# An expert stage with passes of 192 rows, 30 further blocks fed by tables, and rows gathered by token

## The diff under test

- An expert's own pass takes 192 rows. Pairs numbered 192 and above go to blocks of 128 rows, up to 30 of them, each of one expert. Each block is computed behind the pass numbered two higher, whether it holds pairs or not.
- The router scatters token numbers (4 bytes) to a table `Tv` instead of rows; normed rows are stored in order (`H2`) and gathered by token number before each pass. Tables made at the start of the expert stage say which expert and which rows each block has.
- A block's weights are gathered in f32 to `stage` (a block without an expert has all its indices out of bounds, and such rows are skipped), and ScalarE and VectorE cast them to bf16 in six parts.
- 16 experts (the odd ones) are cast in DRAM during the dense stage, 16 are cast by their load; 3 weight slots, 3 row buffers, 2 result buffers.
- The combine has 6 gather buffers for each of the two rows; for every second token tile ScalarE and GpSimd apply the last scale and gain instead of VectorE. `x1` is loaded at the end of the expert stage, since its place is that of `stage`.

```diff
-CAP = 256
+CAP = 192
+NOV = 30
-NPRE = 10
-NSLOT = 4
+NSLOT = 3
+NXB = 3
+NG = 6
-PRE_EXPERTS = [n for n in range(NE) if n % 3 == 2][:NPRE]
+PRE_EXPERTS = [n for n in range(NE) if n % 2 == 1]
@@ SyncE @@
-        for n in range(NE):
-            e.dma_start(out=Xs[n * CAP:(n + 1) * CAP, :].rearrange("(p a) (b c) -> p (a b) c", a=2, c=512), in_=zsrc).then_inc(d_z, 16)
...
+        e.dma_start(out=Tv.rearrange("(p a c) o -> p a (c o)", a=2, c=256), in_=zt[:].bitcast(I32)[:, None, :].to_broadcast([128, 2, 256])).then_inc(d_z, 16)
...
+        for i in range(NE):
...
+            if i == NE - 1:
+
+                e.wait_ge(s_cA, 3 * NOV)
+                e.wait_ge(s_cV, 3 * NOV)
+                for t in range(12):
                     e.dma_start(out=x1[:, t, :], in_=x1d[t * 128:(t + 1) * 128, :]).then_inc(d_x1l, 16)
...
+            e.dma_start(out=Ys[i * CAP:(i + 1) * CAP, :].rearrange("(r p) d -> p r d", p=RP), in_=Yo[:, i % 2]).then_inc(d_ys[i % 2], 16)
+            if i + NSLOT in PRE_EXPERTS:
+                e.wait_ge(s_eP, EUSE[("D3", i)] + 1)
+                plain_weights(e, i + NSLOT)
@@ GpSimd @@
-                        e.indirect_dma_start(out=Xs, out_offset=bass.IndirectOffsetOnAxis(ap=di[:, tt:tt + 1], axis=0), in_=h2b[:, t, :], in_offset=None, bounds_check=NE * CAP + 127, oob_is_err=False).then_inc(d_sc[2 * t + w], 16)
+                        e.indirect_dma_start(out=Tv, out_offset=bass.IndirectOffsetOnAxis(ap=dv[:, w, tt:tt + 1], axis=0), in_=tokid[:, tt:tt + 1], in_offset=None).then_inc(d_sc[2 * t + w], 16)
...
+        def more_weights_in(o):
+
+            e.wait_ge(s_Td, Td.at(0, "W0"))
+            if o:
+                e.wait_ge(s_cA, 3 * o)
+                e.wait_ge(s_cV, 3 * o)
+            e.indirect_dma_start(out=stage, out_offset=None, in_=w_exp, in_offset=bass.IndirectOffsetOnAxis(ap=widx[:, o:o + 1], axis=0), bounds_check=NE * 128 - 1, oob_is_err=False).then_inc(d_st, 16)
...
+        for i in range(NE):
+            if i + 4 < NE:
+                rows_in(i + 4)
+            if i + NSLOT in CAST_EXPERTS:
+                e.wait_ge(s_eP, EUSE[("D3", i)] + 1)
+                casting_weights(e, i + NSLOT)
+            if i >= 1 and i + 1 < NOV:
+                more_rows_in(i + 1)
+            if 1 <= i < NOV:
+                more_weights_in(i)
@@ TensorE @@
+        for i in range(NE):
+            o = i - 2
...
+            gate_up(i)
+            if o >= 0:
+                more_gate_up(o)
+            if i + 1 < NE:
+                turn(i + 1)
+            down(i)
+            if o >= 0:
+                more_hturn(o)
+            if 0 <= o + 1 < NOV:
+                more_turn(o + 1)
+            if o >= 0:
+                more_down(o)
@@ ScalarE (VectorE alike, with the other halves) @@
+        def cast_part(o, c, lo, hi):
+
+            e.wait_ge(d_st, 16 * (o + 1))
+            e.copy(out=wov[:, 4096 * c + lo:4096 * c + hi], in_=stage[:, 4096 * c + lo:4096 * c + hi]).then_inc(s_cA, 1)
...
+            if i + 1 < NE:
+                rows_turned(i + 1)
+            if 0 <= o + 1 < NOV:
+                cast_part(o + 1, 0, 0, 2048)
+            result(i, 0)
+            if 0 <= o + 1 < NOV:
+                cast_part(o + 1, 0, 2048, 4096)
+            result(i, 2)
```

More of the change, by code:

```diff
@@ L18 @@
 FF = 512
-CAP = 256
+CAP = 192
 RP = CAP // 2
-DUMP = NE * CAP
+NOV = 30
 EPS = 1e-6
@@ L117, with expert_uses @@
 SHARED_BANKS = (0, 1, 2, 7)
[L120 to L137, removed]
-PRE_EXPERTS = [n for n in range(NE) if n % 3 == 2][:NPRE]
[L139 to L150, removed]
+CAST_FROM = 24
+CAST_EVERY = 11
+PRE_EXPERTS = [n for n in range(NE) if n % 2 == 1]
+CAST_EXPERTS = [n for n in range(NE) if n % 2 == 0]
+LOADS = {n: sum(1 for m in range(n + 1) if m % NSLOT == n % NSLOT and m % 2 == n % 2) for n in range(NE)}
+def expert_uses():
+    uses = [("T0", 0, "a"), ("T1", 0, "v")]
+    for i in range(NE):
+        o = i - 2
+        if 0 <= o < NOV:
+            uses += [("OG", o, "a"), ("OU", o, "v")]
+        if i + 1 < NE:
+            uses += [("T0", i + 1, "a"), ("T1", i + 1, "v")]
+        uses += [("D0", i, "a"), ("D1", i, "v"), ("D2", i, "a"), ("D3", i, "v")]
+        if 0 <= o < NOV:
+            uses += [("OH", o, "v")]
+        if 0 <= o + 1 < NOV:
+            uses += [("OT", o + 1, "a")]
+        if 0 <= o < NOV:
+            uses += [("OD0", o, "a"), ("OD1", o, "v")]
+    return uses
+EXP_USES = expert_uses()
+EUSE = {(n, i): k for k, (n, i, g) in enumerate(EXP_USES)}
+EDONE = [(g, sum(1 for u in EXP_USES[:k + 1] if u[2] == g)) for k, (n, i, g) in enumerate(EXP_USES)]
 def build():
@@ L368, in build, with matrices @@
+    def matrices(w):
+        return w[:, 0:4096].rearrange("p (k f) -> p k f", f=FF), w[:, 4096:8192].rearrange("p (k f) -> p k f", f=FF), w[:, 8192:12288].rearrange("p (k f) -> p k f", f=D)
+    wgt = [matrices(w) for w in wslot]
+    xw = sb(ex, "xw", [128, 18 * 1024], F32)
+    stage = xw[:, 0:12288]
+    wov = xw[:, 12288:18432].bitcast(BF16)
+    wgo = matrices(wov)
+    x1 = a3(xw[:, 0:NT * D], D)
+    xb = sb(ex, "xb", [RP, NXB, 2, D], BF16)
+    xo = sb(ex, "xo", [128, 2, D], BF16)
     xbT = sb(ex, "xbT", [128, 2, 8, CAP], BF16)
+    xoT = sb(ex, "xoT", [128, 8, 128], BF16)
@@ new lines, in plain_weights, with casting_weights @@
+    def plain_weights(e, m):
+        s = m % NSLOT
+        e.wait_ge(d_pre[m], 48)
+        for c, hw in enumerate((h_wg, h_wu, h_wd)):
+            e.dma_start(out=wslot[s][:, 4096 * c:4096 * c + 4096], in_=Wb[m * 128:(m + 1) * 128, 4096 * c:4096 * c + 4096]).then_inc(hw[s], 16)
+    def casting_weights(e, m):
+        s = m % NSLOT
+        for c, dw in enumerate((d_wg, d_wu, d_wd)):
+            e.dma_start(out=wslot[s][:, 4096 * c:4096 * c + 4096].rearrange("p (a c) -> p a c", a=2), in_=w_exp[m * 128:(m + 1) * 128, 4096 * c:4096 * c + 4096].rearrange("p (a c) -> p a c", a=2)).then_inc(dw[s], 16)
@@ L409, in sp_program @@
                     e.dma_start(out=x1d[(2 * b + t) * 128:(2 * b + t + 1) * 128, :], in_=xt[:, t, :]).then_inc(d_x1s[t], 16)
+            elif st == "D" and n == "T01":
+                for t in range(2):
+                    e.wait_ge(s_Dd, Dd.at(b, "H%d" % t))
+                    e.dma_start(out=H2[(2 * b + t) * 128:(2 * b + t + 1) * 128, :], in_=h2b[:, t, :]).then_inc(d_h2[t], 16)
             elif st == "D" and n == "RK" and b + 1 < NB:
@@ L498, in pool_program @@
             v += 4
-        e.wait_ge(s_kp, 31)
-        npre, nfill = 0, 0
+        e.wait_ge(s_kp, 34)
+        ncast, nstep = 0, 0
         for st, b, n in PLAN:
             par = b % 2
[L504 to L512, removed]
+            nstep += 1
+            if nstep > CAST_FROM and (nstep - CAST_FROM) % CAST_EVERY == 0 and ncast < 3 * len(PRE_EXPERTS):
+                cast_weights(e, ncast)
+                ncast += 1
             if st == "A":
@@ L601, in pool_program @@
[L601 to L611 removed]
+            e.wait_ge(d_h2[t], 16 * NB)
@@ new lines, in rows_in, with more_rows_in @@
+        def rows_in(n):
+            e.wait_ge(s_Td, Td.at(0, "IS"))
+            if n >= NXB:
+                e.wait_ge(s_eP, EUSE[("T1", n - NXB)] + 1)
+            for r in range(2):
+                e.indirect_dma_start(out=xb[:, n % NXB, r, :], out_offset=None, in_=H2, in_offset=bass.IndirectOffsetOnAxis(ap=tidx[0:RP, 32 * r + n:32 * r + n + 1], axis=0)).then_inc(d_xb[n % NXB], 16)
+        def more_rows_in(o):
+            e.wait_ge(s_Td, Td.at(0, "IO"))
+            if o >= 2:
+                e.wait_ge(s_eP, EUSE[("OT", o - 2)] + 1)
+            e.indirect_dma_start(out=xo[:, o % 2, :], out_offset=None, in_=H2, in_offset=bass.IndirectOffsetOnAxis(ap=tidx[:, 64 + o:65 + o], axis=0)).then_inc(d_xo[o % 2], 16)
@@ new lines, in pool_program @@
+        e.memset(fss[:], 0.0).then_inc(s_fz, 1)
+        for i in range(2):
+            e.wait_ge(d_ys[i], 16 * (NE // 2))
+            e.wait_ge(d_yo[i], 16 * (NOV // 2))
+        e.wait_ge(s_Td, Td.at(0, "Y2"))
+        for t in range(NT + 3):
+            if t < NT:
+                sl = t % NG
+                if t >= NG:
+                    e.wait_ge(s_cv, 2 * (t - NG) + 1)
+                e.indirect_dma_start(out=G1[:, sl, :], out_offset=None, in_=Ys, in_offset=bass.IndirectOffsetOnAxis(ap=yidx[:, 0, t:t + 1], axis=0)).then_inc(d_g1[sl], 16)
+                if t >= NG:
+                    e.wait_ge(s_cv, 2 * (t - NG) + 2)
+                e.indirect_dma_start(out=G2[:, sl, :], out_offset=None, in_=Ys, in_offset=bass.IndirectOffsetOnAxis(ap=yidx[:, 1, t:t + 1], axis=0)).then_inc(d_g2[sl], 16)
+            if t >= 3 and t % 2 == 0:
+                u = t - 3
+                e.wait_ge(s_cs, u // 2 + 1)
+                e.wait_ge(d_g3, 16)
+                e.tensor_tensor(out=x1[:, u, :], in0=x1[:, u, :], in1=g3bc[:], op=ALU.mult).then_inc(s_cp, 1)
@@ new lines, in pe_program, with bank, turn @@
+        e.matmul(ps(3, 32, 160), lhsT=nb_b[:], rhs=ustr_b[0:32, 0:32], start=True, stop=False)
```

(153 more changed lines are left out.)

449 lines of the change are left out of this document (245 added, 204 removed).

## What the kernel has to compute

```python
# per layer: x = x + mixer(rms_norm(x)) @ w_out       (dense stage: projection, convolution, gated delta rule)
#            x = x + hier_moe(rms_norm(x)); then a final rms_norm
def hier_moe(h, router_group_w, router_expert_w, w_gate, w_up, w_down):
    group_idx = jnp.argmax(group_logits, axis=-1)                       # top 1 of 4 groups
    ...
    top_p, top_local = lax.top_k(jax.nn.softmax(exp_logits, axis=-1), TOP_K)   # top 2 of 8 experts in it
    gate = group_prob * top_p / jnp.sum(top_p, axis=-1, keepdims=True)
    ...
    a = xblk @ w_gate[e]; b = xblk @ w_up[e]        # 1024 -> 512
    y = (jax.nn.silu(a) * b) @ w_down[e]            # 512 -> 1024
    # out[token] += y * gate, whatever the number of tokens of an expert
```

## Where the time went without the edit

| what | before |
|---|---|
| time, median of 3 | 1802.03 us (1798.04 to 1811.95) |
| the profiled execution: time, span | 1802.53 us, 1800.9 us |
| spans of the 8 cores | 1773.9 to 1800.9 us |
| PE, PEld, DVE, ACT, POOL busy | 57%, 39%, 36%, 30%, 14% |
| DMA queues of GpSimd and of SyncE, share of 16 engines | 40.3% and 20.4% |
| DMA moved | 254.10 MB in 61856 packets |

### One profiled run, no edit

How to read it: one execution, slowest core, us unless ns; L and a number is a source line. 1 busy time by engine, 2 the same in 40 slices (tenths; PEclk the granted TensorE clock), 3 DMA queues, 4 the chain that set the end, 5 groups by cost and what they waited for, 6 DMA issues and landing times.

```text
span 1800.9 us, 26404 instructions; the slowest of 8 cores (1773.9 to 1800.9 us)
## 1 busy us (share of the span) xinstructions
PE 1018.8 (57%) x9168; PEld 696.1 (39%) x9168; DVE 650.2 (36%) x1384; ACT 537.5 (30%) x1012; POOL 253.0 (14%) x407
## 2 busy tenths in 40 slices
PE   0718586484873847838655436646646656656500
PEld 0506354262551634616433324434534434434300
DVE  0506365373564644646444201101111111111265
ACT  0514545254352543534523101101111111111222
POOL 4111111312103021030120100000000000000142
PEclk9958687695875968859676668878878878878855
DMA  9980252543535335234361599899889889889354
GB/s 179 246 256 2 47 94 49 116 73 94 95 48 117 72 94 87 57 94 107 67 142 62 127 216 221 178 238 196 195 242 187 193 225 201 193 223 180 103 171 158
DMA packets 61856, 254.10 MB, mean 141 GB/s; under 512 B 7392, under 2 KB 24416, under 8 KB 47456
## 3 DMA queue, kind: packets, MB, share of 16 engines
q0 software_dynamic: 18800, 126.91, 40.3%
q1 hardware_dynamic: 42928, 125.51, 20.4%
HBM read 303.26 MB, written 90.70 MB: 219 GB/s over the span
## 4 chain that ended last, share of the span: by engine, by line
PE 32%; DMA 23%; DVE 14%; issue 11%; ACT 11%; SPq 6%; POOL 1%; DVEq 1%; ACTq 0%; POOLq 0%
DMA xb<-Xs_scr 10%; DMA Ys_scr<-Yo 10%; PE psum L663 7%; PE psum L880 6%; SPq L397 6%; PE psum L863 4%; PE psum L816 3%; PE psum L870 3%; DVE hT L1199 2%; PE psum L853 2%; DMA Xs_scr<-h2b,d2i 2%; DVE x L1424 1%; DVE x L1421 1%; DVE St L1297 1%; ACT fjunk L1147 1%
## 5 line engine op out<-in xcount | busy, mean ns | idle before, releaser
L663 PE MATMUL psum<-hT,win 128*128 128x256 bf16 x1792 | 250.6, 302 | 1.9 <-issue 1.9
L663 PEld LDWEIGHTS psum<-hT,win 128*128 128x128 bf16 x1792 | 184.9, 108 | 42.0 <-issue 2.7
L853 PE MATMUL psum<-ident_b,xb 128*128 128x128 bf16 x512 | 45.9, 261 | 231.0 <-DMA xb<-Xs_scr 125.5
L880 PE MATMUL psum<-wd,hmid 128*128 128x512 bf16 x512 | 128.4, 408 | 32.7 <-DVE hmid L1406 27.1
L863 PE MATMUL psum<-xbT,wg 128*128 128x256 bf16 x1024 | 129.3, 289 | 18.8 <-DVE xbT L1402 18.8
L853 PEld LDWEIGHTS psum<-ident_b,xb 128*128 128x128 bf16 x512 | 40.8, 119 | 238.7 <-issue 236.9
L1406 DVE TENSOR_TENSOR hmid<-sil,psum 128x1024 bf16<-128x1024 f32 x32 | 39.1, 1222 | 235.5 <-PE psum L870 235.5
L863 PEld LDWEIGHTS psum<-xbT,wg 128*128 128x128 bf16 x1024 | 104.9, 103 | 42.9 <-issue 21.6
L1413 DVE CAST Yo<-psum 128x512 bf16<-128x512 f32 x64 | 43.6, 691 | 209.5 <-DMA Ys_scr<-Yo 131.5
L1180 DVE SCALAR_TENSOR_TENSOR acc<-raw,dcw_s,acc 128x256 f32<-128x256 f32 x288 | 118.0, 481 | 2.8 <-ACT acc L992 2.4
L870 PE MATMUL psum<-xbT,wu 128*128 128x256 bf16 x1024 | 117.0, 273 | 0.0
(11 more groups left out here) (266 smaller groups left out, 1764.1 us busy)
## 6 DMA issues: line engine op xcount, KB each, us to landing
wg<-w_gate POOLq DMA_DIRECT2D x22, 1024.0 KB, 15.0
wu<-w_up POOLq DMA_DIRECT2D x22, 1024.0 KB, 21.9
wd<-w_down POOLq DMA_DIRECT2D x22, 1024.0 KB, 28.4
Xs_scr<-zt SPq DMA_DIRECT2D x32, 512.0 KB, 7.8
xb<-Xs_scr SPq DMA_DIRECT2D x32, 512.0 KB, 18.9
Ys_scr<-Yo SPq DMA_DIRECT2D x32, 512.0 KB, 10.6
Wb_scr<-w_gate POOLq DMA_DIRECT2D x10, 1024.0 KB, 10.7
Wb_scr<-w_up POOLq DMA_DIRECT2D x10, 1024.0 KB, 10.9
```

The source lines that it names most:

```text
L663: mm = e.matmul(ps(bk, TB, TB * j), lhsT=win[:, i0 + j, kc, :], rhs=hT[:, kc, :], start=(kc == 0), stop=(kc == 7))
L853: mm = e.transpose(tb[:, kc * RP:(kc + 1) * RP], xb[:, par, r, kc * 128:(kc + 1) * 128], ident_b[0:RP, 0:RP])
L880: mm = e.matmul(ps(4 + v % 4, 512, 0, 0, RP), lhsT=hmid[:, par, fc, r * RP:(r + 1) * RP], rhs=wgt[s][2][:, fc, dh * 512:(dh + 1) * 512], s ...
```

## On the chip

Change in run time: +6.7%.

The kernel after takes 1925.01 us (median of 4, 1919.95 to 1966.07) beside 1800.89 us before: a ratio of 1.0666, 95% interval 1.0611 to 1.0722. It is slower by 124 us, and the time lies above the range of the prediction. The ratio leaves out the run at 1966.07 us, in which one half of the cores had a lower clock than the other; without it the median is 1920.67 us, 120 us more than before.

What follows compares the result with a forecast made beforehand. The prediction took the pass over the experts to be bound by DMA. Its terms (zeros, end, token table, passes) summed as 1802 - 45 - 20 + 15 + 80 = 1832 us, range 1730 to 1905.

Steps and rivals of the forecast that it cites:

- The pass over the experts: Expert stage: the mean pass was to be 24.3 us, 2.5 above before, with every second pass at 28 us.
- The term of +80 us: Expert stage: time added by the longer mean pass, 2.5 us a pass over 32 passes, 80 us in all.
- The 20 us: Expert stage: length of a pass without stalls, with TensorE's work per pass going from 12.8 to 17 us.
- the credits beside the passes: Outside the expert passes: 45 us less for zeros, 20 less at the end, 15 more for the token table.
- the sum of 1832: Whole kernel: the predicted time in us, 1802 - 45 - 20 + 15 + 80.
- the credit of 45: Start of the kernel: 45 us less because 16.8 MB of zeros are no longer written in the first 120 us.
- Zeros: Start of the kernel: leaving out the writing of 16.8 MB of zeros was to save 45 us.
- Tables: Before the first gather of the expert stage: reading the token table back was to add 15 us.
- The end: End of the kernel, 101 us: six buffers and the last product shared out were to save 20 us.
- The way to the other side: Expert stage: empty gathers pass the casting loads or find them landed, all passes take 20 us, time near 1700 us.

## Afterwards

### Why the prediction was wrong

**The main cause.** The kernel became slower because the 30 further blocks, all empty here, still run, and cost 216 us: with them left out the kernel takes 1709 us and not 1925. All but 5 us of that lie in the passes over the experts (medians of the cores). Two things were shown to lengthen them. First, the pass waits for a gather that moves nothing: it stands in GpSimd's queue behind a casting load of 3 MB, and the casts that need it begin 20 us after its issue. With that gather alone left out the kernel took 1842 us, 83 less; with all gathers kept and nobody waiting for them it took 1845. Second, every unused row is gathered from token 0's row in DRAM, the same 2 KB again and again. With differing token numbers in the unused entries (and the weight gather still left out) the kernel took 1734 us, another 108 less, and a packet of two rows 202 ns in place of 473. With both taken away the kernel is 4% faster than before and not 7% slower; it is then no usable kernel, since blocks that hold pairs need their weights. The 108 us are not all the blocks': spreading the rows also serves the unused rows of the own passes, which the run without blocks still gathers from token 0, and how they divide was not measured. Nor was a kernel with spread rows and the gather in place, so what the rows cost while the wait is there is not shown.

**The pass over the experts: the wait right, the size in part by luck.** The forecast was a mean pass of 24.3 us: every second pass at 28 us, because the blocks' weight gather stands behind a casting load, and the others at 20 (the mean of these two is 24.0). The trace has a mean of 24.1, with passes of some 17 and 32 us in turn. So the wait was where it was said to be, the long pass was 4 us longer and the short one 3 us shorter, and the two errors cancel. The term of +80 us measured about +90. The 20 us were put down to TensorE's longer work; a pass in which nothing waits takes 16.6 us, with TensorE busy for 15.4 of them. What else lengthens passes is the DMA: the blocks' compute alone, with none of their transfers, added 18 us to 31 passes, and the DMA was at 0.97 to 0.99 of its time in every run that took the wait away. The slow row gathers were not in the forecast at all. In the kernel after the waits leave the DMA share at 0.73, which seems to leave room for them (a packet of two rows takes 269 to 404 ns there, by core); they set the time once the waits were gone.

**The step that failed: the credits beside the passes.** The sum took off 45 us for the zeros that are no longer written and 20 us at the end, and added 15 for the tables, 50 us less in all. It was some 27 us more: the first gate product of the passes comes 34 us later (medians of the cores), and 7 us are won at the end. With the pass term this is 87 of the 93 us by which the sum of 1832 missed. The largest part is the credit of 45: the router's last scatter, which ends the dense stage, was to come that much earlier and comes 18 us later (1020.5 us in place of 1002.9).

- Zeros: the second block of the dense stage did start 26 us earlier (its first projection product at 114.5 us in place of 140.5), and TensorE did 36 us of work between 60 and 120 us in place of 25, but at the start of the last block the lead was down to 14 us. So 26 of the 45 us were won, and 12 of them lost again by then.
- The last block: from its first projection product to the last scatter it takes 222 us and not 191, for which the sum had nothing. 18 more casts in DRAM than before end late, and with the first expert's loads they keep the DMA engines full (a share of 1.14 from 900 to 950 us on core 6) while the block loads its x: these loads land 37 us after their issue (median), against 3.5 before. With the casts issued at every 9th step and not every 11th, the first gate product came 24 us earlier and the time was 27 us less.
- Tables: the forecast of 15 us was right. From the last scatter to the first gate product 26 us pass and not 10 (medians of the cores), and 9 of the 16 are the scatter's end: the load that waits for it is issued 12 us after it, against 3.
- The end: with six gather buffers and a shared last product it takes 110 us and not 117, so 7 are won and not 20.

**The way to the other side.** It was said that with gathers that pass the casting loads or find them landed the time is near 1700 us. The nearest test, no gather at all, gave 1842: the condition was not enough, since the slow row gathers then kept the mean pass at 21.8 us. With those spread as well, the time did come to 1734.

### What to carry to other kernels

Fill the unused entries of an index table with differing rows, not with zeros: the unused rows are read too, and with one row read over and over a packet took twice the time or more (473 ns against 202). A gather that engines wait for should not stand in a queue behind a large load that nobody needs yet, and putting it in front within one pass takes away only part of the wait when the load lasts longer than a pass: the time fell by 64 us, and 160 of 193 us of waiting stayed. When work is taken off the start of a kernel, ask what the stage next does with the time: here other transfers, issued later, took it back.

### What the runs showed of the hardware that was not expected

- Reading one 2 KB row of DRAM again and again is slow: a packet of two rows takes 473 ns in the mean with all unused rows those of token 0 and 202 ns with differing rows, and the DMA moves 203 against 244 GB/s at the same share of 0.99.
- A row that an indirect gather skips is still a packet, of 4 bytes: the 30 empty gathers make 4321 packets, 144 for each 128 rows, and 0.02 MB. The profile's line of HBM traffic counts them in full all the same (the kernel after, then the run with the gather left out):

```profile
HBM read 514.59 MB, written 92.03 MB: 316 GB/s over the span
```

```profile
HBM read 325.85 MB, written 92.03 MB: 227 GB/s over the span
```

  The 189 MB between them were never moved, as the packets show; that line can't be taken for traffic when rows are skipped.
- A scatter of 4-byte numbers lands late. Kernel after, then the kernel before with its rows of 2 KB, the last scatter and the load that waits for it:

```profile
1032.95 0.97 POOL L655 DMA_INDIRECT Tv_scr<-tokid,dv  x1 [0.30 <-issue]
...
1048.32 0.33 SPq L495 DMA_DIRECT2D ts_i<-Tv_scr  x1
```

```profile
1009.90 0.97 POOL L579 DMA_INDIRECT Xs_scr<-h2b,d2i  x1 [0.30 <-issue]
...
1013.03 0.32 SPq L426 DMA_DIRECT2D xb<-Xs_scr  x1
```

  15.4 us against 3.1 on these cores, 10.4 to 15.4 against 3.1 to 3.3 on all eight, with the DMA engines idle by the windows (share 0.00 from 1034 to 1048 us, core 6). The stores that the load also waits for had landed by 1019 us. Why was not tested.
